# Moving one slice of filling matmuls ahead of a semaphore wait in an RWKV-7 recurrence

### What does this kernel compute?

```python
def wkv_scan(s0, r, decay, k, v, kk, a):
    def step(s, inp):
        r_t, w_t, k_t, v_t, kk_t, a_t = inp
        sa = jnp.einsum("bhij,bhj->bhi", s, -kk_t)
        s = (s * w_t[:, :, None, :] + sa[..., None] * (kk_t * a_t)[:, :, None, :]
             + v_t[..., None] * k_t[:, :, None, :])
        return s, jnp.einsum("bhij,bhj->bhi", s, r_t)
    ...
    s, o = lax.scan(step, s0, xs)
```

### Which lines change?

The call that issues filling slot 3n moves from behind the multiplication by `ee` (L962) to ahead of the wait for the copy of r. TensorE's queue then reads, within a step: r, the products that need only v and x, slot 3n, the multiplication by `ee`, slot 3n+1, the products with sa, slot 3n+2. The matmuls and their operands stay the same, and so do the other engines' programs.

```diff
                     if n >= 1:
                         for d in half:
                             pe.matmul(bank[d, 1, at:at + HS], arT[d, p % 2, n, 1, :], x[d, :], start=False, stop=False)
+                    fill(p + 1, 3 * n)
                     pe.wait_ge(r_ready, NPC * p + n + 1)
                     for d in half:
                         mm = pe.matmul(bank[d, 0, HS:2 * HS], ee[d, n, :], r_sb[d, :], start=True, stop=True)
                     mm.then_inc(sa_mm, 1)
-                    fill(p + 1, 3 * n)
                     fill(p + 1, 3 * n + 1)
                     pe.wait_ge(sa_ready, NPC * p + n + 1)
                     for d in half:
```

### What did one profiled run look like?

The page is one execution under the profiler, slowest core; times in us unless marked ns, Lnnn a source line. Parts: engine busy times, 40 slices in busy tenths (PEclk is TensorE's granted clock), DMA queues, the critical chain, the costliest instruction groups (busy, mean ns, idle before and its releaser), DMA issues. The chain is left out here.

```text
span 2390.1 us, 47179 instructions
## 1 busy us (share of the span) xinstructions
PE 2156.6 (90%) x20794; PEld 1417.8 (59%) x20794; DVE 907.6 (38%) x1765; ACT 634.9 (27%) x1433; POOL 316.7 (13%) x288
## 2 busy tenths in 40 slices
PE   7999999999999999979986999968898787898499
PEld 4576685775857758545643555535566565677243
DVE  4253452534625336222232303350321776344510
ACT  6222222312222222122122122131221565222100
POOL 0000020110201102020002213001000565121000
PEclk9999999999999999999898999989997999899599
DMA  6000010000100001025011112000002000796301
GB/s 249 29 20 11 15 35 19 29 20 10 40 19 29 21 10 40 19 95 185 1 49 79 59 51 109 1 0 35 27 27 71 1 1 1 275 331 243 145 36 39
DMA packets 51776, 147.84 MB, mean 62 GB/s; under 512 B 11332, under 2 KB 20868, under 8 KB 50037
## 3 DMA queue, kind: packets, MB, share of 16 engines
q1 hardware_dynamic: 40356, 99.51, 11.8%
q0 software_dynamic: 11216, 45.33, 5.2%
HBM read 123.58 MB, written 21.24 MB: 61 GB/s over the span
## 5 line engine op out<-in xcount | busy, mean ns | idle before, releaser
L755 PE MATMUL psum<-xT,rw_w 128*128 128x384 f32 (+1 forms) x1152 | 397.7, 484 | 2.8 <-PEq L169 2.8
L2046 PE MATMUL psum<-kvq_w,xT 128*128 128x384 f32 (+1 forms) x864 | 283.0, 490 | 13.1 <-POOL kvq_w L2000 13.1
L755 PEld LDWEIGHTS psum<-xT,rw_w 128*128 128x128 f32 x1152 | 206.1, 189 | 119.9 <-issue 9.4
L2046 PEld LDWEIGHTS psum<-kvq_w,xT 128*128 128x128 f32 (+1 forms) x864 | 159.1, 185 | 135.3 <-issue 22.5
L1292 DVE SCALAR_TENSOR_TENSOR rwkv_xs<-psum,rwkv_pc,rwkv_xsc 128x64 f32<-128x64 f32 x90 | 25.6, 284 | 237.4 <-PE psum L968 237.4
L1951 PE MATMUL psum<-xT,yT 128*128 128x512 f32 (+1 forms) x216 | 98.2, 605 | 13.7 <-DMA xT<-in_w_out 13.7
L1097 ACT COPY rwkv_r_sb<-psum 128x64 f32<-128x64 f32 x96 | 20.4, 212 | 326.4 <-PE psum L948 294.6
L723 POOL DMA_DIRECT2D out<-rwkv_s x6 | 5.6, 941 | 758.5 <-ACT rwkv_out_p L1118 758.5
L2112 DVE TENSOR_REDUCE kvq_ss<-kvq_sq 128x6 f32<-128x384 f32 (+1 forms) x36 | 19.9, 552 | 217.5 <-ACT kvq_sq L2084 217.4
L1461 PE MATMUL psum<-xT,y_r 128*128 128x512 f32 (+1 forms) x180 | 88.6, 626 | 8.6 <-DMA y_r<-gated 8.6
L1529 PE MATMUL psum<-xT,gate_w 128*128 128x384 f32 (+1 forms) x288 | 93.0, 473 | 1.9 <-POOL gate_w L1518 1.9
(11 more groups left out here) (427 smaller groups left out, 3849.7 us busy)
## 6 DMA issues: line engine op xcount, KB each, us to landing
xT<-in_cache_k SPq DMA_DIRECT2D x64, 384.0 KB, 6.0
samp_vp<-in_cache_v POOLq DMA_DIRECT2D x64, 384.0 KB, 4.9
rw_w<-in_w_in SPq DMA_DIRECT2D x28, 512.0 KB, 3.6
kvq_w<-in_kv_w SPq DMA_DIRECT2D x4, 1536.0 KB, 6.3
front_w<-in_mem_w_kv SPq DMA_DIRECT2D x2, 2048.0 KB, 13.9
x_rows<-in_x_p SPq DMA_DIRECT2D x8, 512.0 KB, 13.5
h<-in_x_p SPq DMA_DIRECT2D x8, 512.0 KB, 13.8
residual<-h POOLq DMA_DIRECT2D x8, 512.0 KB, 2.9
```

Source lines behind the costliest of these rows:

```text
L755: mm = pe.matmul(out, w[:, load % 2, k, :], xT[:, k, a:b], start=(k == 0), stop=(k == KC - 1))
L2046: mm = pe.matmul(bank[0:r, j % 6, 0:W], xT[:, k, n * P:n * P + r], w[:, i % 2, k, :], start=(k == 0), stop=(k == KC - 1))
```

### How fast was the old version?

| | |
|---|---|
| time, median of 3 runs | 2394.24 us (2391.78 to 2401.17) |
| the profiled execution | 2391.78 us, span 2390.1 us |
| TensorE matmul busy | 2156.6 us (90%) |
| VectorE, ScalarE, GpSimd busy | 907.6, 634.9, 316.7 us |
| recurrence and what lies between, 480 to 1031 us | TensorE matmul busy 535.29 of 551.00 us, granted clock 1.00 |
| copy of r, ScalarE L1097 | 96 times, mean 212 ns |
| copy of sa, VectorE L1286 | 96 times, mean 225 ns |

### What was predicted before the run?

The prediction took TensorE's own time per recurrence step as the bound: about 0.15 us more in 96 steps, 14 us, less 3.1 us of waits for r and perhaps 1 us in first steps, about +10, 2404 us, between 2396 and 2411.

### Faster or slower?

The edit cost 0.62% of the run time.

The change took 2410.2 us (median of 5 runs, 2408.53 to 2415.01) against 2395.42 us before (median of 5 runs too): ratio 1.0062, 95% interval 1.0042 to 1.0083, so 10 to 20 us slower, the middle 14.8. The profiled execution took 2412.64 us with a span of 2411.0 us.

The account below looks back on a forecast made before the run.

Parts of the forecast that it names:

- What bounds the stretch: In the 96 recurrence steps TensorE's own time per step counts, not the latency of the chain through ScalarE and VectorE.
- new wait for the copy of sa: Behind one fill less, the 0.225 us copy of sa stays covered by at least two passes (0.65 us); none counted.
- What the move removed: A short stall from L959 to L962, 0.24 us, most of it the rest of the wait for r.
- The sum: Extra time in 96 steps less the waits for r that come back: about +10 us, 2404 us.
- The extra per step: Path outside the fill in each recurrence step: 0.66 us in place of 0.50, about 0.15 more, 14 us in 96 steps.
- the change from large to small: TensorE's return from large passes to the 64x64 block at L962, put at 0.18 us per step.
- The long waits for r: TensorE's named waits for the copy of r in the recurrence, 3.1 us in all, were to come back.
- The first step of each pair: Fewer matmuls cover r there, so perhaps 1 us was to come back.
- The way to the other side: Hidden change of shape, only stalls removed: 0.13 us in 96 steps and 3.1 us, near 2380; over 0.5% faster given 0.07.
- The range: Kernel time between 2396 and 2411 us; within 0.5% given 0.56, slower by over 0.5% given 0.37.

### Why was the prediction right in its direction and short in its size?

**The main cause.** The kernel became 14.8 us slower (ratio 1.0062, 1.0042 to 1.0083), 14.3 of them inside the recurrences, because each of the 96 recurrence steps now interrupts its run of 128x128 matmuls once more with a 64x64 block. One interruption costs about 0.34 us, taken from start to start: 0.10 from the last small block to the first large pass (0.21 against 0.12 between small blocks), 0.10 in that pass (0.43 against 0.32), 0.09 from the last large pass to the next small block (0.42 against 0.32), and 0.05 in that block. Against this stands the wait for the copy of r that the move removes, 0.17 to 0.18; nearly every step grew by the difference, 0.165 us. A kernel with one such interruption added at another place in 80 steps, and nothing else changed, was 28.5 us slower (ratio 1.0123); its recurrences grew by 0.33 us per step in the five pairs concerned. The Trainium skill, TensorEngine Tiling (Array Packing), Key Properties, states that changing the tiling mode drains TensorE; the trace agrees, with 94 new pauses of about 0.5 us in the weight loads ahead of the multiplication by `ee`.

**What bounds the stretch: right.** The prediction took TensorE's own time per step as the measure, not the latency of the chain through ScalarE and VectorE, and counted no new wait for the copy of sa; the profile after names none on the matmuls. In an otherwise unchanged kernel, filling less work behind the copy of sa, without a further interruption, left the time at a ratio of 1.0008 (0.9999 to 1.0017), and the interruption with most of the filling kept behind the copy of sa still cost 1.0043 (1.0028 to 1.0057). So the rival cause, that the copy of sa has less work to hide behind, is not it.

**What the move removed: right in kind.** The wait for the copy of r is real, but small. Putting one 64x64 block that runs in any case ahead of it, with no interruption added, shortened the distance to the multiplication by `ee` from 0.24 to 0.13 us and the kernel to a ratio of 0.9962. In the ninth step of each pair, where r is ready in any case, the last small block and this multiplication together took 0.33 us up to the fill before the change, and 0.50 in an ordinary step. So the whole wait costs 0.17 to 0.18. The change removes it and pays 0.34 us for it.

**The sum: too small by about a third.** The prediction counted about 10 us; the recurrences grew by 14.3 us (587.4 to 601.7), and the medians say 14.8. The mechanism was right, its terms were mis-sized, and one was left out:

- The extra per step was put at 0.15 us, 14 us in all, though the prediction's own terms, 0.66 against 0.50, give 0.16 and 15.4. From step to step it measured 0.16 to 0.17 in nearly all steps, 0.165 x 96 = 15.8 us. The 0.18 in it that was read as the change from large to small is 0.09 there and 0.10 in the first large pass, which leaves the sum as it is.
- The long waits for r were to give back 3.1 us. They stood in two steps of the last pair, and these became only 0.64 and 1.11 us shorter, 1.75, or 2.1 with the extra of 0.165 in each set aside. Waits of 0.6 us at a matmul of the tail and 0.2 at the multiplication by `ee` took most of the rest.
- The first step of each pair was to give back 1 us in all. It grew by 0.06 us where the others grew by 0.165, so 0.6 us.
- A step was missed: the ninth of each pair, where TensorE waits for another copy ahead of L954, so that r is ready in any case. There was no wait for r to remove there, and the step grew by 0.34 us, the bare price of the interruption, 1.1 us more in six pairs.

15.8 - 2.1 - 0.6 + 1.1 = 14.2 us, against the 14.3 by which the recurrences grew. All four errors point the same way.

**The way to the other side: wrong.** That the change of shape might be hidden once the small weights need not wait for r, which would have ended near 2380 us, didn't happen: r was ready in nearly all steps, and the pause came in 94 of them all the same. The way from the small shape to the large one had to be free as well for that, and it still took 0.10 us more than the way between small blocks.

**The range.** 2396 to 2411 us held the 2410.2, close to its upper end. The time was put most likely within 0.5% and came out 0.62% above, in the part given 0.37.

### What carries over to other kernels?

Before filling a wait on TensorE with other work, set the wait against the price of the interruption: here about 0.34 us for each 64x64 block that splits a run of 128x128 matmuls, against a wait that cost 0.17 to 0.18 us. Fill a short wait with a block of the shape that already runs, as the deferred 64x64 block did, and move large fill only between places where the shape changes anyway.

### What was not expected of the hardware?

A part with 64 rows of contraction and 128 columns counts as a third shape: between large matmuls its two passes of 384 columns take 0.84 us from start to start in place of 0.65, and the run ahead of it pays about 0.18 us as well. Where the filling behind the copy of sa was cut, such a part came from the edge of a run into its middle in three steps of each of five pairs, at about 0.2 us a time; that is 3 of the 3.6 us by which the recurrences grew. Nor was it expected how exactly steps repeat: in the profile before, the same step of the second and the fourth pair differs by at most 0.01 us, while the stage behind the last pair, which no run changed, varies by some 5 us among the six profiles.
